# Nine chunk runs of TensorE written out one behind another in a one-layer hybrid trunk kernel

**Profiler page.** How to read it: one execution, slowest core, us unless ns; L and a number is a source line. 1 busy time by engine, 2 the same in 40 slices (tenths; PEclk the granted TensorE clock), 3 DMA queues, 4 the chain that set the end, 5 groups by cost and what they waited for, 6 DMA issues and landing times.

```text
span 5460.0 us, 97481 instructions
## 1 busy us (share of the span) xinstructions
PE 5354.9 (98%) x38870; PEld 5243.5 (96%) x38870; DVE 2335.2 (43%) x3887; ACT 784.1 (14%) x1693; POOL 2789.1 (51%) x1576
## 2 busy tenths in 40 slices
PE   7999999999999899999999999999999999999998
PEld 6999999999999899999999999999999999999997
DVE  7834342223521699386454333333333333333334
ACT  5520000011100100486000000000000000000001
POOL 4554444444555456433555555555555555555554
PEclk9999999999999999999999999999999999999999
DMA  3332222233343222355433222222222222222222
GB/s 110 99 112 77 71 82 85 89 97 114 121 157 106 83 86 93 115 185 195 147 122 120 101 92 94 102 91 94 103 90 102 95 92 101 94 92 101 94 94 90
DMA packets 232909, 571.48 MB, mean 105 GB/s; under 512 B 53904, under 2 KB 103312, under 8 KB 227472
## 3 DMA queue, kind: packets, MB, share of 16 engines
q1 hardware_dynamic: 232592, 566.54, 30.3%
HBM read 492.19 MB, written 74.28 MB: 104 GB/s over the span
## 4 chain that ended last, share of the span: by engine, by line
PE 97%; DVE 2%; issue 1%; ACT 0%; DMA 0%; SPq 0%; DVEq 0%; ACTq 0%
PE ps L1685 90%; PE aux L2006 2%; PE aux L1841 2%; PE ps L1718 0%; PE aux L1967 0%; DVE nt L1058 0%; PE aux L1749 0%; PE aux L1909 0%; DVE rst L1076 0%; DVE oa L1526 0%; DVE mg L1058 0%; DVE xl L1064 0%; DMA mg<-in_x 0%; PE aux L1911 0%; PE aux L1933 0%
## 5 line engine op out<-in xcount | busy, mean ns | idle before, releaser
L627 POOL CAST wh<-wr 128x1024 fp32r<-128x1024 f32 x782 | 833.4, 1066 | 2556.1 <-PE ps L1685 1412.0
L629 POOL TENSOR_TENSOR wl<-wr,wh 128x1024 fp32r<-128x1024 f32 x782 | 1942.2, 2484 | 62.6
L1685 PE MATMUL ps<-xp,wh 128*128 128x288 f32 (+1 forms) x7552 | 1811.5, 323 | 0.2 <-issue 0.2
L1685 PE MATMUL ps<-yp,wh 128*128 128x432 f32 (+1 forms) x6144 | 1611.7, 336 | 1.4 <-issue 1.4
L1685 PE MATMUL ps<-xp,wl 128*128 128x288 f32 x4544 | 1327.7, 292 | 0.0
L1685 PEld LDWEIGHTS ps<-xp,wh 128*128 128x128 f32 x7552 | 1241.6, 188 | 18.9
L1685 PE MATMUL ps<-yp,wl 128*128 128x288 f32 x4096 | 1206.0, 294 | 0.0
L1685 PEld LDWEIGHTS ps<-yp,wh 128*128 128x128 f32 x6144 | 1040.6, 188 | 22.5 <-issue 1.5
L1685 PE MATMUL ps<-xh,wh 128*128 128x288 f32 x3296 | 993.6, 301 | 1.8 <-DVE yt L1355 1.8
L1685 PE MATMUL ps<-xl,wh 128*128 128x288 f32 x3296 | 974.4, 296 | 0.0
L1685 PE MATMUL ps<-xh,wl 128*128 128x288 f32 x3296 | 970.9, 295 | 0.0
(11 more groups left out here) (269 smaller groups left out, 3801.0 us busy)
## 6 DMA issues: line engine op xcount, KB each, us to landing
wr<-in_w SPq DMA_DIRECT2D x786, 512.0 KB, 3.3
gates_s<-gbuf SPq DMA_DIRECT2D x12, 3072.0 KB, 11.9
gtile<-gates_s SPq DMA_DIRECT2D x32, 1152.0 KB, 6.5
gl<-hid_s SPq DMA_DIRECT2D x32, 288.0 KB, 3.7
hid_s<-gl SPq DMA_DIRECT2D x28, 288.0 KB, 4.5
qkv<-qkv_s SPq DMA_DIRECT2D x9, 768.0 KB, 4.9
mg<-in_x SPq DMA_DIRECT2D x4, 1152.0 KB, 12.7
qkv_s<-lo SPq DMA_DIRECT2D x16, 288.0 KB, 3.0
```

What stands on the lines that cost most here:

```text
L627: pool.tensor_copy(high[u][:, :, :], wr[u][:, :, :]).then_inc(S["hi_done"], 1)
L629: pool.tensor_tensor(low[u][:, :, :], wr[u][:, :, :], high[u][:, :, :].bitcast(F32), ALU.subtract).then_inc(S["lo_done"], 1)
L1685: mm_ = pe.matmul(two(out) if len(moving.shape) == 3 else out, weights[w][:, t, :], moving, start=first and t == tiles_[0] and not more, s ...
```

**Starting point.**

| quantity | before |
|---|---|
| time, median of 3 runs | 5456.84 us (5455.77 to 5459.25) |
| time of the profiled execution | 5461.85 us |
| its span | 5460.0 us, 97481 instructions |
| granted TensorE clock, mean | 0.995 |
| PE busy | 5354.9 us (98%), 38870 matmuls |
| PEld busy | 5243.5 us (96%) |
| VectorE busy | 2335.2 us (43%) |
| ScalarE busy | 784.1 us (14%) |
| GpSimd busy | 2789.1 us (51%) |
| DMA | 571.48 MB, mean 105 GB/s |

**Computes.**

```python
proj = xn @ w_in                      # split into sc_b, sc_c, sc_h, dn_qkv, z, beta, a, gates
def step(s, xs):                      # one chunk, for 8 heads of 128 x 128
    qk_i, qg_i, kd_i, u_i, w_i, gl_i = xs
    v_new = u_i - w_i @ s
    o_i = qg_i @ s + qk_i @ v_new
    s = s * exp(gl_i) + kd_i.T @ v_new
    return s, o_i
...
merged = sigmoid(gate_sc) * y_sc + sigmoid(gate_dn) * y_dn
h = h + merged @ w_o
h = h + peer(rms_norm(h))             # final RMSNorm follows
```

**Patch.** The call of `chunks` in TensorE's program is replaced by a Python loop, which writes the nine runs out one behind another, each with its chunk number and index as constants. The other engines' programs keep the helper and its two loops.

```diff
@@ TensorE's program
-        chunks(pe, delta)
+        for n in range(NCH):
+            half = NSC // 2
+            delta(n, "B" if n < half else "C" if n < NSC else "Z", n if n < half else n - half if n < NSC else 0)
```

**Forecast.** The prediction took TensorE to bound the kernel (97% of the chain that ended last). Four jump periods less four clean ones, 101.07 + 101.60 + 100.36 + 100.50 - 4 x 96.49 = 17.6 us, gave 5456.84 - 17.6 = 5439.2 us, range 5434.5 to 5446.0.

**Effect.** Run time stayed within half a per cent, down by 0.31%.

With TensorE's nine runs written out the kernel takes 5442.05 us (median of 8 runs, 5441.55 to 5442.78), against 5459.36 us for the kernel before in the same comparison (5455.77 to 5461.35): 17.3 us less, ratio 0.9969, 95% interval 0.9958 to 0.9980. The profiled execution took 5441.99 us, its span is 5440.2 us with 97170 instructions; the mean granted clock is 0.996.

The account below looks back on a forecast made before the run.

Parts of the forecast that it names:

- a stall of TensorE in the chunk stage goes straight into the time: Chunk stage: TensorE bounds the kernel, 97% of the chain that ended last, so its stalls there add directly to the time.
- The sum of 17.6 us: Chunk periods 2, 3, 6 and 7: 101.07 + 101.60 + 100.36 + 100.50 - 4 x 96.49 us saved, all on TensorE's path.
- the clean period of 96.49 us: Period opening with the boundary from chunk 3 to chunk 4, crossed without a jump; taken as what jump periods would reach.
- register counts and their increments cost nothing: TensorE's chunk loops: dropping the increments behind register waits should bring nothing beside the 17.6 us.
- the other engines' own jumps stay hidden: VectorE, ScalarE and GpSimd, busy 36, 10 and 41 us of 100, keep their loops; their jumps should not show.
- long straight code is not fetched too late: Against the rival of six runs each stalling 4.4 us at their start, 5465.6 us; slower by over 0.2% had chance 0.03.
- "the jumps" cost 4.4 us each: TensorE's jumps back into chunks 2, 3, 6 and 7: 4.4 us is what a jump was said to cost now.
- the pause also costs slower matmuls: Behind the 2.25 us stall at the first jump: granted clock 0.98 against 1.00 in the clean period, so some matmuls slower.

**Why the prediction was right, and where its reason fell short.**

The main cause of the measured outcome: the kernel before made TensorE wait for instructions at four jumps back in its two chunk loops, because the body was fetched anew in every round and its first instruction happened to lie an estimated 32 to 36 instructions ahead of the end of a block of 256, in which TensorE's program is brought in. Each jump cost about 4.2 us, and writing the runs out removed them. 5459.36 us became 5442.05.

- That a stall of TensorE in the chunk stage goes straight into the time: held. The four chunk periods that open with a jump fell by 16.7 us in the two traces, and the medians by 17.3; the remaining 0.6 us is well inside the spread of the kernel before (5455.8 to 5461.4). The two profiled executions differ by 19.8 us. Most of the rest is a stall of 1.37 us and what follows it behind the program's last loop, which the kernel before has in its trace and the kernel after does not; the prediction had no term for it.
- The sum of 17.6 us: held, slightly too large. It took the clean period of 96.49 us as the floor for all four. Periods of chunks 2 and 3 have a floor of 96.93, since VectorE reads out a short-convolution product there for which TensorE waits about 0.4 us in each; that is 2 x 0.44 = 0.9 us of sum that was not there. The forecast of 5439.2 us lay 2.9 us under the measured 5442.05, and 2.5 of that came from its base, a median of three runs (5456.84 us) where eight give 5459.36.
- That register counts and their increments cost nothing: held. With the runs of all four chunks 4 to 7 taking their counts from registers in a loop of two rounds, these periods were 96.48 and 96.49 us, as with constants.
- That the other engines' own jumps stay hidden: held. They kept their loops, and the periods of chunks 4 to 7 at which they jump are 96.48 us, as are those at which they don't.
- That long straight code is not fetched too late: held. Nine runs of 941 matmuls behind one another show no stall for issue at all. The Trainium skill, "Runtime: NRT & Kernel Launch", section "Instruction fetch mechanics", states that the sequencer fetches 16 KiB blocks of 256 instructions by itself, that the fetch ahead is sequential and the crossing into the next block mostly hidden; the trace agrees, with packets of 16.4 KB, one per 256 instructions on average in the stage of the written-out kernel.
- That "the jumps" cost 4.4 us each, as if any jump over that much code did: wrong as a general statement, though the sum did not need it. Four added jumps over a few instructions left the time at 5441.86 us. A single jump over two runs cost nothing (96.48 us) until its target was moved by 198 instructions, which made it cost 4.5 us. And the kernel before, with its code moved by 120 instructions and all four jumps kept, made them for free, but lost 5.5 and 5.0 us where it left the two loops, to stalls of 2.39 and 3.28 us with only 7 and 3 small matmuls done and to slower matmuls behind them. The same section of the Trainium skill says that a taken branch whose target is not in the current pair of blocks waits until the target's block is fetched. The trace agrees for the loops without the prefetch hint: the first jump stalled 2.06 us before any matmul of the new run. It does not agree for the code moved by 120 instructions: there TensorE jumped back over more than seven blocks' worth of instructions without a wait, and the queue of its program moved no packet between 568.84 and 793.92 us. The trace without the hint shows a second wait beside it, for the block behind the target's, which the hint does not hide (2.14 us after 14 matmuls), and the moved code a wait at a loop's exit.
- That the pause also costs slower matmuls: held. Behind the 2.25 us stall the granted clock was 0.50 for 12 matmuls in 2.5 us, and in that period 1.81 of 4.14 us were slower matmuls.

The exits of the two loops stalled in the moved code because the block behind the loop was not yet there: the last packet before came over 220 us earlier, and the next one started within the stall or 0.04 us ahead of it. Why nothing brought that block in ahead of time is not shown; no run took the hint away with the code in that place. Nor is it shown which of two things freed the four jumps when the code moved by 120 instructions, the place of the target or that the loop bodies were no longer fetched. For a body that is fetched anew the place alone is shown, by the single jump over two runs.

**What to carry to other kernels.**

When a loop body is much longer than a block of instructions, look at each engine's idle time for "issue" just behind the loop's boundaries: a stall after a fixed small number of instructions points to a jump's target (or a loop's end) just ahead of the end of an instruction block. Look also at the packets of the instruction queue in the loop: none at all means that the body stays at hand. Writing the loop out removes the risk at both ends; moving the code by padding removed one kind of stall and made the other here. A boundary that is crossed in straight code in the same trace, beside one that is crossed by a jump, gave the gain of these boundaries in advance to within a microsecond here. Code elsewhere moves too: a change of length shifts every later loop against its blocks, and stalls of 1.4 to 1.7 us came and went there.

**What the runs showed of the hardware.**

- TensorE's program comes in packets of 16.4 KB, in straight code one per 256 instructions run on average. A taken jump over a few instructions costs nothing that can be measured.
- A loop body can stay at hand: two bodies of about 1946 instructions ran their second and third rounds without one packet of instructions where they touched an estimated eight blocks. The same bodies were fetched anew in every round (18 packets in two rounds) where they touched an estimated nine.
- A jump back over a body that is fetched anew stalled TensorE by 2.2 to 2.8 us where only 12 to 16 pairs of weight load and matmul followed in the target's block, and not at all in the one case where most of the block followed. Without the hint there was one more stall, of 1.9 to 3.4 us.
- A loop's exit can stall in the same way: 2.39 us after 7 and 3.28 us after 3 of the small matmuls. A shift of code elsewhere in a program, by 120 or 198 instructions here, so moved the time by 4 to 5.5 us at each such boundary.
